# Moved gate products, a moved split and moved waits in the two attentions of a decoder layer

### What does this kernel compute?

```python
h = concat(meta_tokens, x)                       # 16 + 1024 tokens, 1024 wide, float32
h = h + 0.5 * swiglu_ffn(rms_norm(h), ...)
h = h + token_mixing(rms_norm(h), ...)
h = h + 0.5 * swiglu_ffn(rms_norm(h), ...)

def token_mixing(u, ...):
    fq, fk, fv, f_logit, c_q, c_kv, k_rope, gate_logit = split(u @ w_in)
    o_fox = attention(rms_norm(fq), rms_norm(fk), fv, cumsum(log_sigmoid(f_logit + b_forget)))  # 8 heads of 64
    q  = rope(rms_norm(rms_norm(c_q) @ mla_w_uq))                                               # 8 heads of 64 + 32
    k, v = rms_norm(concat(k_nope, k_rope)), ...  # from rms_norm(c_kv) @ mla_w_ukv
    o_mla = attention(q, rope(k), v)
    g_fox, g_mla = split(sigmoid(gate_logit + b_gate))
    return (g_fox * (o_fox @ w_branch_fox) + g_mla * (o_mla @ w_branch_mla)) @ w_out
```

### What does the change do?

In the forgetting attention the wait for the fifth unit's scaled values moves from the first maxima product to the second, the broadcast of the sixth unit's root moves one product earlier, VectorE splits the fourth unit before it scales the fifth (it was the other way round), and the sixth unit is scaled and split one step of the maxima earlier. In the latent attention two groups of gate products of most heads move from steps 8 and 9 to step 6, just ahead of the last broadcast; in the first head two move from steps 11 and 13 to step 5. Of the last head's 32 groups, 16 stay in the steps of the head before it and 16 move into the last head's own steps, with two of the copies that empty their bank. The first head's last split moves two steps later. The number of products is the same.

```diff
@@ -1886,9 +1886,10 @@
                     out = MAXB[y % 2]
                     if y == 0:
                         wait(pe, qk_done, p, NU, NU - 2)
-                        wait(pe, x_done, p, NU, NU - 1)
                         pe.wait_ge(cum_in, 32 * (p + 1))
                         pe.wait_ge(rows_set, 4)
+                    if y == 1:
+                        wait(pe, x_done, p, NU, NU - 1)
                     if x == SHORT and h == 0:
                         wait(pe, qk_done, p, NU, NU)
                     wait(pe, max_read, p, PM, y - 1)
@@ -1947,7 +1948,7 @@
                         broadcast(NU - 2)
                     elif (c, k) == (0, 2):
                         sums(NU - 1)
-                    elif (c, k) == (1, 2):
+                    elif (c, k) == (1, 1):
                         broadcast(NU - 1)
                     elif (c, k) == (2, 1):
                         values(0)
@@ -2105,13 +2106,15 @@
                         forget_scan(1)
                         forget_copy(2)
                         split_cum(0, slice(0, QK_TOKENS[2][0]))
+                    if step == NU:
+                        split_lo(step - 3)
                     if step >= 2:
                         scale(step - 2)
                     if first and step == 2:
                         forget_decay(2)
                         forget_scan(2)
                         split_cum(1, slice(QK_TOKENS[2][0], T))
-                    if step >= 3:
+                    if 3 <= step < NU:
                         split_lo(step - 3)
                     if first and step == 4:
                         dve.wait_ge(const_done, 2)
@@ -2121,9 +2124,9 @@
                 for x in range(NM):
                     if x == 1:
                         split_lo(NU - 2)
-                    if x == SHORT - 3:
+                    if x == SHORT - 4:
                         scale(NU - 1)
-                    if x == SHORT - 1:
+                    if x == SHORT - 2:
                         split_lo(NU - 1)
                     maxima(0, x)
                 join_maxima(0)
@@ -2284,20 +2287,31 @@
         block = s.enter_context(nc.Block())
 
         GROUPS = {(w, x): 1 for w in range(14) for x in range(2)}
-        GROUPS.update({(0, 1): 2, (1, 1): 2, (3, 1): 2, (4, 1): 2, (11, 1): 2, (12, 1): 2, (13, 0): 0, (13, 1): 0})
+        GROUPS.update({(0, 1): 2, (1, 1): 2, (3, 1): 2, (4, 1): 2, (11, 1): 2, (12, 1): 2, (13, 0): 0, (13, 1): 0,
+                       (6, 1): 3, (8, 0): 0, (9, 0): 0})
         assert sum(GROUPS.values()) == 32
         COPY_AT, HI_AT, LO_AT = (2, 5, 9, 12), {3: 2, 4: 3, 10: 0, 11: 1}, {4: 2, 5: 3, 11: 0, 12: 1}
 
         FIRST = {(w, x): 0 for w in range(-1, 14) for x in range(2)}
-        FIRST.update({(-1, 0): 1, (-1, 1): 4, (0, 0): 1, (0, 1): 2, (5, 0): 1, (5, 1): 1})
+        FIRST.update({(-1, 0): 1, (-1, 1): 4, (0, 0): 1, (0, 1): 2, (5, 0): 1, (5, 1): 3})
         FIRST.update({(w, x): 1 + 2 * x for w in range(1, 5) for x in range(2)})
-        FIRST.update({(w, 0): 1 for w in range(8, 14)})
+        FIRST.update({(w, 0): 1 for w in (8, 9, 10, 12)})
         assert sum(FIRST.values()) == 32
-        COPY_FIRST = (0, 2, 4, 13)
+        COPY_FIRST = (0, 2, 4, 12)
+
+        LAST_BUT_ONE = {(w, x): 0 for w in range(14) for x in range(2)}
+        LAST_BUT_ONE.update({(w, 1): 1 for w in (0, 1, 2, 3, 4, 7, 8, 9, 10, 12)})
+        LAST_BUT_ONE.update({(5, 0): 1, (5, 1): 2, (6, 0): 1, (6, 1): 2})
+        COPY_LAST_BUT_ONE = (5, 12)
+        IN_LAST = {(w, x): 0 for w in range(14) for x in range(2)}
+        IN_LAST.update({(w, 1): 1 for w in (0, 1, 2, 3, 4, 6, 7, 8, 9, 10)})
+        IN_LAST.update({(5, 0): 1, (5, 1): 2, (11, 0): 1, (11, 1): 2})
+        COPY_IN_LAST = (5, 11)
+        assert sum(LAST_BUT_ONE.values()) == 16 == sum(IN_LAST.values())
 
         def groups(w, x, plan):
-            before = sum(n for at, n in plan.items() if at < (w, x))
-            return range(before, before + plan[w, x])
+            before = sum(n for at, n in plan.items() if at < (w, x)) + (16 if plan is IN_LAST else 0)
+            return range(before, before + plan.get((w, x), 0))
 
         def first_hi(act, x):
             act.wait_ge(gate_in[x // 2], 16)
@@ -2356,21 +2370,25 @@
                 upto(sp, logit_copied, 4, p, h, j + 1)
                 sp.dma_start(g.dram["logit"][2 * p + h, j // 2, :, half(j)], logit[j % 2][:, :]).then_inc(logit_out[j % 2], 16)
 
-            def around(p, h, more=True):
+            def around(p, h):
                 store_logits(p, h, 0)
                 store_logits(p, h, 1)
-                if more:
-                    load_gate(p, h + 1, 0)
+                load_gate(p, h + 1, 0)
                 store_logits(p, h, 2)
                 maxima_rows(p, h)
                 store_logits(p, h, 3)
-                if more:
-                    load_gate(p, h + 1, 1)
+                load_gate(p, h + 1, 1)
 
             def pair(p, last=False):
                 if not last:
                     weights(p + 1, 0)
-                around(p, 1, more=not last)
+                    around(p, 1)
+                else:
+                    store_logits(p, 1, 0)
+                    store_logits(p, 1, 1)
+                    maxima_rows(p, 1)
+                    store_logits(p, 1, 2)
+                    store_logits(p, 1, 3)
                 if not last:
                     weights(p + 1, 1)
                     around(p, 2)
@@ -2483,7 +2501,7 @@
 
             def copy_logits(p, h, w, at=COPY_AT):
                 if w in at:
-                    j = at.index(w)
+                    j = at.index(w) + (2 if at is COPY_IN_LAST else 0)
                     upto(act, logit_ready, 4, p, h, j + 1)
                     upto(act, logit_out[j % 2], 32, p, h, 16 * (j // 2))
                     nc.scalar.copy(logit[j % 2][:, :], GATE[:, :]).then_inc(logit_copied, 1)
@@ -2507,10 +2525,12 @@
                     if more:
                         split_hi(p, h + 1, w - 3)
                     exponential(p, h, w)
+                    if not more:
+                        copy_logits(p, h, w, COPY_IN_LAST)
                     if more:
                         square(p, h + 1, w)
                         spread(p, h + 1, w - 1)
-                        copy_logits(p, h + 1, w)
+                        copy_logits(p, h + 1, w, COPY_AT if next_gate else COPY_LAST_BUT_ONE)
                         root(p, h + 1, w)
                         values_hi(p, h + 1, w)
                         gate_weights(p, h + 1, w, more=next_gate)
@@ -2676,17 +2696,21 @@
                     values(p, h, 0)
                     values(p, h, 1)
 
-            def head(p, h, more=True):
+            def head(p, h, more=True, plan=GROUPS):
                 for w in range(NW):
                     if more:
                         maxima(p, h + 1, w, 0)
-                        gates(p, h + 1, w, 0)
+                        gates(p, h + 1, w, 0, plan)
+                    else:
+                        gates(p, h, w, 0, IN_LAST)
                     scores(p, h, w)
                     if more and w < NU:
                         products(p, h + 1, w)
                     if more:
                         maxima(p, h + 1, w, 1)
-                        gates(p, h + 1, w, 1)
+                        gates(p, h + 1, w, 1, plan)
+                    else:
+                        gates(p, h, w, 1, IN_LAST)
                     if more and 1 <= w <= NU:
                         broadcast(p, h + 1, w - 1)
                     if shifted(p, h, w):
@@ -2697,7 +2721,7 @@
                         prepare(p, h + 1, w)
 
             def pair(p, last=False):
-                head(p, 0)
+                head(p, 0, plan=LAST_BUT_ONE if last else GROUPS)
                 head(p, 1, more=not last)
             pe.wait_ge(normed, 6)
             gates(0, 0, -1, 0, FIRST)
@@ -2800,8 +2824,10 @@
             def first_roots(w):
                 if w < NU:
                     mean_squares(0, 0, w)
-                if 1 <= w <= NU:
+                if 1 <= w < NU:
                     split_lo(0, 0, w - 1)
+                if w == MAXIMA_FROM:
+                    split_lo(0, 0, NU - 1)
                 if w < NU:
                     scale(0, 0, w)
                     turn(0, 0, w)
```

### What does the profiler show before the change?

How to read it: one execution, slowest core, us unless ns; L and a number is a source line. 1 busy time by engine, 2 the same in 40 slices (tenths; PEclk the granted TensorE clock), 3 DMA queues, 4 the chain that set the end, 5 groups by cost and what they waited for, 6 DMA issues and landing times. The chain is left out here.

```text
span 2479.8 us, 36640 instructions
## 1 busy us (share of the span) xinstructions
PE 2380.2 (96%) x14064; PEld 2112.5 (85%) x14064; DVE 1421.8 (57%) x2147; ACT 956.3 (39%) x1619; POOL 421.6 (17%) x548
## 2 busy tenths in 40 slices
PE   7999999999999999999999999989989999999999
PEld 7999999999998888977777787778868888887887
DVE  8665555555556576563555554554386666556553
ACT  6333323333434544443343333453353333333331
POOL 0033200000022101101233333332302232000000
PEclk8999999999989999989899999999999999999999
DMA  5466633375421000010111111034514665328552
GB/s 193 135 204 211 205 125 108 132 281 189 163 108 30 27 27 0 27 33 22 34 42 38 38 37 50 18 144 168 189 52 153 226 220 174 128 73 306 204 198 98
DMA packets 132698, 297.99 MB, mean 120 GB/s; under 512 B 10096, under 2 KB 57072, under 8 KB 129216
## 3 DMA queue, kind: packets, MB, share of 16 engines
q1 hardware_dynamic: 132544, 295.88, 34.4%
HBM read 206.99 MB, written 88.72 MB: 119 GB/s over the span
## 5 line engine op out<-in xcount | busy, mean ns | idle before, releaser
L1083 DVE TENSOR_TENSOR f_w_lo<-f_rw,f_w_hi 128x1024 fp32r<-128x1024 f32 x154 | 195.4, 1269 | 219.6 <-ACT f_w_hi L595 219.6
L846 PE MATMUL f_ps<-u_hi,f_w_hi 128*128 128x260 f32 (+1 forms) x1056 | 280.6, 320 | 10.4 <-DVE u_lo L1021 10.2
L846 PE MATMUL f_ps<-u_hi,f_w_lo 128*128 128x260 f32 (+1 forms) x1056 | 280.2, 320 | 0.0
L846 PE MATMUL f_ps<-u_lo,f_w_hi 128*128 128x260 f32 (+1 forms) x1056 | 280.1, 320 | 0.0
L846 PE MATMUL f_ps<-f_far_hi,f_w_hi 128*128 128x260 f32 (+1 forms) x792 | 214.3, 325 | 18.5 <-DVE f_ev L1099 8.7
L595 ACT CAST f_w_hi<-f_rw 128x1024 fp32r<-128x1024 f32 x154 | 160.9, 1046 | 163.4 <-PE f_ps L846 159.6
L846 PE MATMUL f_ps<-f_far_hi,f_w_lo 128*128 128x260 f32 (+1 forms) x792 | 212.9, 324 | 0.0
L846 PE MATMUL f_ps<-f_far_lo,f_w_hi 128*128 128x260 f32 (+1 forms) x792 | 212.8, 323 | 0.0
L846 PEld LDWEIGHTS f_ps<-u_hi,f_w_hi 128*128 128x128 f32 x1056 | 175.9, 190 | 25.8 <-issue 11.4
L846 PEld LDWEIGHTS f_ps<-u_lo,f_w_hi 128*128 128x128 f32 x1056 | 175.9, 189 | 13.9
L846 PEld LDWEIGHTS f_ps<-u_hi,f_w_lo 128*128 128x128 f32 x1056 | 175.6, 189 | 13.9
(11 more groups left out here) (392 smaller groups left out, 5930.6 us busy)
## 6 DMA issues: line engine op xcount, KB each, us to landing
f_rw<-in_gu SPq DMA_DIRECT2D x88, 512.0 KB, 4.2
f_rw<-kept_dsum SPq DMA_DIRECT2D x32, 704.0 KB, 4.7
f_rw<-kept_hid SPq DMA_DIRECT2D x33, 520.0 KB, 5.5
f_rw<-in_down SPq DMA_DIRECT2D x24, 704.0 KB, 4.1
f_rw<-kept_hid SPq DMA_DIRECT2D x33, 512.0 KB, 5.2
h_in<-in_wd SPq DMA_DIRECT2D x11, 1024.0 KB, 6.9
kept_dsum<-h_in SPq DMA_DIRECT2D x44, 256.0 KB, 2.9
h_out<-in_wd SPq DMA_DIRECT2D x11, 1024.0 KB, 7.0
```

Source lines behind the costliest of these rows:

```text
L846: last = nc.tensor.matmul(out[:, b, 0:N], w[:, c], u[:, b * N:(b + 1) * N], start=(j < 3 and k == 0 and i == 0), stop=(k == 3 and i == 2), ...
L1083: nc.vector.tensor_tensor(slot(w_lo, st), src, slot(w_hi, st).bitcast(F32), ALU.subtract).then_inc(wlo_done, 1)
```

### How long did it take before?

| what | before |
| --- | --- |
| time, median of 3 runs (lowest to highest) | 2476.88 us (2474.71 to 2487.64) |
| the profiled execution: its own time, its span | 2481.61 us, 2479.8 us |
| TensorE busy, matmuls | 2380.2 us, 96% of the span |
| VectorE, ScalarE, GpSimd busy | 1421.8, 956.3, 421.6 us |
| mean granted TensorE clock | 0.974 |

### Did it help?

The kernel now needs 0.78% less time.

| what | before | after |
| --- | --- | --- |
| time, median (lowest to highest), 7 runs each | 2484.36 us (2474.71 to 2488.78) | 2462.93 us (2461.44 to 2464.48) |
| the profiled execution: its own time, its span | 2481.61, 2479.8 us | 2461.44, 2459.7 us |
| TensorE busy, matmuls | 2380.2 us | 2372.8 us |
| mean granted TensorE clock | 0.974 | 0.980 |

The ratio of the times is 0.9922, with a 95% interval of 0.9902 to 0.9943: 0.8% faster. The kernel before varies by some 14 us from run to run; the median of the three runs that stand ahead of the prediction, 2476.88 us, is 7.5 us under that of the seven.

A forecast was written before the change was run, and what follows sets the result against it. TensorE was taken to bound both attentions, so only stops in its fixed order could be won: 8 + 6.5 + 1.5 + 2 + 1.5 - 3, about 16.5 us off 2476.9, giving 2460 us, range 2448 to 2471.

The forecast's parts named there:

- 8 us had been taken for it: Forgetting attention: splitting first brings low parts sooner to the maxima products, winning 8 of 10.1 us of stops.
- 6.5 us had been taken: Later latent heads: two more gate groups ahead of the last broadcast hide root stops, 6.5 us off.
- the 3 us set aside for all such steps: Steps losing groups stop more for VectorE's maxima, the thinner last head but one for its roots: 3 us back.
- 1.5 us had been taken for a stop: First latent head: the change reaches only the last of four root stops, 1.5 us off.
- about 2 us for the low clock: First latent head, steps at a clock of 0.60: two groups fewer there, or a shorter drop, give perhaps 2 us.
- the 3.5 us: First latent head: 1.5 us for its last root stop and perhaps 2 us for its low clock, taken together.
- 1.5 us for the last head's idle TensorE time: Last latent head: its own gate groups should fill 1.8 us of idle TensorE time, 1.5 us off.
- The fear that the thinner head would lose its clock: Head losing 16 groups stops at every root, clock halves, about 15 us beyond all gains, near 2490 us; slower 0.04.

The follow-up runs named there:

- the first four experiments: Against the kernel before, one part of the change alone each: forgetting attention 0.9971, first latent head 0.9983, later heads' groups 0.9977, last head's gate products 0.9994.

### Why was the prediction right?

The kernel became faster by 0.8%, 2462.93 us where 2460 was forecast. The reasoning was that TensorE bounds both attentions and stops only where its fixed order runs into an input that isn't there, so stops taken away are time won. That held: no product was removed, and of the 20 us between the two profiles 15.4 are idle time of TensorE that is gone, 9.1 of it in the forgetting attention and 5.5 in the later latent heads. Most of the rest is one stretch at half clock in the first latent head that is gone. That the number came so close is partly luck: the forecast started from 2476.9 us, 7.5 us under the median of seven runs, and its sum of 16.5 us was some 4 us less than the two profiles differ by.

The main cause has three parts of like size, and each won time alone: 0.9971 of before, 0.9983 and 0.9977 (2475.31, 2477.65 and 2477.41 us, beside 2482.39 for the kernel before). With the fourth part, the last head's products split over two heads, which did nothing clear of noise (0.9994), the four make about 0.75%, where the whole change has 0.78%.

In the forgetting attention, the stops of the maxima products for low parts, 10.1 us in all, disappeared, and the stretch became 8.5 us shorter; 8 us had been taken for it. With this part alone the kernel took 2475.31 us. The larger part of it is VectorE's order: with the split moved ahead of the scaling and nothing else, the first stop of the second pair fell from 1.79 to 0.80 us, the stops for the sixth unit stayed, and TensorE's idle time in the stretch fell by 5.4 us, where all three edits took off 8.9. The wait moved to the second product and the earlier sixth unit took the rest. Some of the 10.1 us came back as stops for VectorE's reductions, 4.9 us after 3.1.

In the later latent heads, two gate groups of 0.70 us moved ahead of the last root broadcast removed seven stops of 1.1 us; 6.5 us had been taken, and alone this edit won about 6.2 us in the trace. The steps that lost the groups cost less than the 3 us set aside for all such steps: with this edit alone one new stop of 0.5 us appeared.

In the first latent head 1.5 us had been taken for a stop and about 2 us for the low clock. The profiles of before and after differ there by 5.9 us. But the half clock of the profile before was a long one: its 20 us had a mean clock of 0.57. Of five other kernels that leave this head as it was, three had 0.83 and took 96.81 to 96.98 us instead of 99.75, one had 0.74 (97.10 us), and one had 0.57 again (99.59 us). Against the three at 0.83 the edit is worth 3.1 to 3.2 us, about 1.2 of them idle time and 1.9 busy time of TensorE. With this part alone the time was 0.9983 of before (about 4 us, interval 1 to 7); the whole change without it had a ratio of 0.9935 where the whole change had 0.9922, with intervals that overlap. So the 3.5 us were about right for a short drop and too little for a long one.

That the half clock hangs on what the edit does to this head is shown by eight profiles: six kernels that keep the stop of 1.66 or 1.67 us have it right after (mean clock 0.57 to 0.83 over 20 us), two that cut it to 0.28 us or less have 1.00. The edit also took two groups out of later steps and moved the last split, and no run parts the stop from these. Nor is the length of the stop enough by itself, since the same head's earlier stop of 1.7 us is followed by full clock in all eight. The page "TensorE: Matmul & The Clock Gate" of the Trainium skill names, under "What's actually happening", two rates that the clock gate grants, 1.2 and 2.4 GHz, and says that the number of slow matmuls at a kernel's start differs between runs of the same kernel. The trace agrees on the two rates: most gate products took 0.63 us in the stretch at half clock before and 0.40 us at full clock after. The page speaks of the start of a kernel; here the slow stretch lies in the middle of one, and its length differs too, with mean clocks of 0.57, 0.74 and 0.83 after the same stop.

One term of the sum came to nothing: 1.5 us for the last head's idle TensorE time, filled by half of its gate products. The filling happened (idle time 2.15 to 0.77 us), but the head that gave the 16 groups up stopped 1.15 us more, for rows of maxima, a scaled unit and squares, and the two heads took 81.30 us before and 81.27 us after. With that edit alone they took 81.30 us and the kernel 0.9994 of before. The prediction had set 3 us aside for such new stops, in all the heads that lose groups and for the roots of this one, but the stops for roots fell there from 1.1 to 0.7 us. It is even a small loss beside the other edits: with only the later heads' two groups moved, the last two heads took 80.31 us, about 1 us less than with the whole change. The fear that the thinner head would lose its clock, near 2490 us, didn't come true: its granted clock stayed 1.00.

Together, 8.5 us from the forgetting attention, 5.7 from the later heads, 5.9 from the first and nothing from the last pair make the 20.1 us between the two profiles. The sum before had 16.5. Its 3 us for new stops are already inside these measured differences and did not come on top, and the long half-clock stretch of the profile before gave 2.4 us more than was taken for the first head. The forgetting attention gave 0.5 us more, the last pair 1.5 and the later heads 0.8 us less than was taken.

### What carries over to other kernels?

Where one engine bounds and its order is fixed, list its stops by what ends them and see what the ending engine was doing: if it idled and then did something else first, swap the two. Work that fills a stop has to come from a place that stays full without it; half of one head's products, moved to fill 1.4 us in the next, opened 1.15 us where they had been, and beside the other edits that was a loss of about 1 us in the traces. Before crediting a part with the difference of two traces, check in a third kernel, in which that part is unchanged, whether the stretch moves by itself: here it did, by 3 us.

### What did the runs show of the hardware?

Time and granted clock go together in the kernel before: of its 28 runs beside the first four experiments the fastest took 2476.17 us at a mean clock of 0.978 and the slowest 2492.46 us at 0.968. The whole change was at 0.978 to 0.981 in its seven runs and varied by 3 us only. A stretch at half clock also differs in length inside the forgetting attention. In the profile after, a window over 14 us of the third pair's scores has:

```profile
965.60:979.60 14.00, 13.62 (x43) 11.66 (x44) 11.41 (x26) 5.54 (x13) 0.00 (x0) 0.51 0.00 0
```

The stretch between the pair's two transposes of maxima was 2.2 us longer there than in the profile before (16.97 against 14.76 us, at mean clocks of 0.66 and 0.88), although TensorE was busy for 13.62 of the 14 us.
